# A hybrid encoder layer on eight cores: projections, triangles and index scores in another order

## The chip, the cores and the metric

The kernel runs on one Trainium2 chip, on 8 cores at once. Each core has its own engines: TensorE (PE in the profile; its weight loads are PEld), VectorE (DVE), ScalarE (ACT), GpSimd (POOL) and SyncE (SP), which mostly issues transfers (DMAs). Matmuls write to PSUM, from which DVE or ACT must read a result ("evacuate" it) before the place is used again. The metric is the device time of the slowest core, in microseconds. Times of before: 399.24 us median of three runs, 398.45 to 410.39.

## What is computed

One layer over 16 learned meta tokens and 512 tokens of width 1024. One input projection `p = LN(x) @ w_in` feeds two groups of heads; their outputs go through one output projection and a gated convolutional FFN. Cut to what matters:

```
h  = LN([meta, x])                      # T = 528 rows
p  = h @ w_in                           # columns: q 256, kv 128, index key 64, index weight 8 | r, k, v 512 each, decay 64, rate 64, gate 128
# A) attention with an index: 8 heads of 64
q, q_idx = rms(c_q) @ w_uq, rms(c_q) @ w_iq
k, v     = rms(c_kv) @ w_ukv
k_idx    = LN(k_idx_raw)
score    = sum_h relu(q_idx_h . k_idx) * w_idx_h
keep the 132 keys with the highest score (of those visible), softmax with a distance penalty, @ v
# B) RWKV-7: 8 heads of 64; for each token t
S = S * w_t + (S a_t) b_t^T + v_t k_t^T ;  y_t = S r_t
# then
x = LN(alpha * h + [ya, yb] @ w_out);  x = LN(alpha * x + (gelu(conv(gate)) * val) @ w_down)
```

## The kernel before

Each core computes 64 tokens of the output. The keys, values and the recurrence over all 528 rows are computed by every core, so there is no exchange between cores. For its own 64 tokens a core needs a window of 66 rows, whose r, query and gate columns are projected apart (`pw`).

The chunked form of the recurrence works on pairs of chunks of 64 tokens, five pairs (0 to 4). For each pair there is a triangular block matrix (`ba_p`, "triangles") whose 16 x 16 diagonal pieces are inverted for all pairs at once (`inv_n`, on DVE and POOL), after they went through memory and back (`blocks_in`, `blocks_out`); then, for each pair, transposes to tokens (`tk`), further triangles (`ka`, `br`), solves (`u0`, `nu`, `u`), and products that carry the state (`kx`, `qg`, `hy`, `zy`).

All engines have a program of their own, written by hand, and all of them walk one list of steps, `MIXERS` (made by `mixers()`): PE issues the matmuls of a step, DVE or ACT evacuates it in the same order, and semaphores tie them. `merged(a, b)` lays two lists into each other by the numbers of `WEIGHT`. Each step that writes PSUM takes the next of four slots, and `begin` waits for the step four places earlier to be evacuated. So the list decides for each engine what stands behind what. Its names, besides those above:

- `p_x`: a projection of 48 matmuls with the 528 rows (x: k0 to k3, wa, ki, v0 to v3, kv). Weights come in units of 512 KB into a ring of four places (`w_raw`); unit u is loaded by SP when unit u - 4 has been used. ACT makes a unit's high part (`w_hi`, L896), DVE, or POOL for `POOL_UNITS`, its low part (`w_lo`, L499), each into a ring of three. `pw` uses eight units raw (L1726).
- `kn_j`, `ft_j` (j 0 to 3): the norms of the rwkv keys, and the features of the triangles (`Aa`, `BT`, `KT`): seven operations on DVE (L1322 to L1334) and one on POOL (L814).
- `kmean`, `kvar`: the layer norm of the index keys (DVE, L1271 to L1279). `ssq`, `sskv`: the rms norms of queries and kv. `widx`, `qi`: index weights and queries. `ix_h`: index scores of a head, ACT takes the relu, DVE adds them into `SC`.
- `qp`, `kp`, `vp`: query, key and value projections of the attention.
- `top_k`: 17 rounds of a maximum of eight and their replacement in `SC` (DVE, L1303 and L1306). `EARLY_TOP` of them stand before the merged part.
- `S_h`, `E_h`, `V_h`, `T_h`, `O_h`: logits, exponentials, their sum, transposes and values of head h. PE works on S, T and O. `S_0` on DVE (L1414) needs the finished `SC`.

The order before, in the list's own words, from the features on:

```
... kn_0 kn_1 ft_0 p_v0 kn_2 ft_1 kn_3 ft_2 pw ft_3 pwT ba_0 ba_1 p_v1 rd ba_2 ba_3 p_kv ba_4 kmean ssq p_v2
kvar widx qi invb sskv inv0_0 p_v3 inv0_1 ix_0 ... ix_7 qp tk_0_0 inv_0 kp_0 ... inv_9 ka_2 bo br top_0 ... top_5
u0_1 top_6 nu_1 ... top_14 hy_1 top_15 top_16 zy_1 S_0 u_2 E_0 S_1 zy_2 V_0 E_1 tk_3_0 tk_3_1 S_2 ka_3 V_1 kx_2
T_0 u0_3 E_2 qg_2 S_3 V_2 nu_3 T_1 hy_2 O_0 ... zy_4 O_1 E_4 tk_4_0 tk_4_1 S_5 ka_4 kx_3 ...
```

Of the kernel before, what the change touches and what calls it, by code (L numbers as in the profile page):

```python
# [287 lines left out]
def layer(nc, x_rows, real, far, ln_in_g, ln_in_b, w_in, q_norm_g, w_uq, kv_norm_g, w_ukv, w_iq,  # L288
# [3 lines left out]
    with ExitStack() as ctx:  # L292
# [244 lines left out]
        def _(sp):  # L537
# [125 lines left out]

            for n in range(3):
                product(sp, f"vp_{n}")
            for n in range(NJ):
                product(sp, f"kp_{n}")
# [1423 lines left out]
```

## Time and profile before

| | |
|---|---|
| median of three runs | 399.24 us |
| the profiled execution | 399.19 us |
| its span (core 7, the slowest) | 397.5 us, granted clock 0.851 |
| spans of the eight cores | 382.4 to 397.5 us |
| PE busy | 327.9 us (83%) |
| DVE busy | 208.3 us (52%) |
| ACT busy | 126.0 us (32%) |
| POOL busy | 82.3 us (21%) |

1.7 us of the profiled execution lie outside the span. In 40 slices of the span, digits in tenths of busy time and of TensorE's full clock:

```
PE   0139999997689998994369799999975899999991
DVE  2989221499963399499989764332143103040303
PEclk9999989998969997799555699755599698999997
```

A slice is 9.9 us. Slices 20 to 22 (189 to 219 us) hold the rounds of `top`: PE is at 3 to 9 tenths, at a clock of 0.5. In slices 27 to 29 PE is full, and the clock is again 0.5. Where a row gives windows, the columns are: the stretch in us from the span's start, its length, then for PE, PEld, DVE, ACT and POOL the busy time and in brackets the number of instructions, then the granted clock of TensorE as a share of 2.4 GHz, the share of DMA and the GB/s moved.

### The profile page before, as it was taken

To read this page: it belongs to the slowest core of one execution; us is meant where nothing else is said; L and a number is where in the kernel's file an instruction comes from. 1 tells how busy PE (TensorE), PEld (TensorE's weight loads), DVE (VectorE), ACT (ScalarE), POOL (GpSimd) and SP (SyncE) were. 2 spreads that over 40 slices of the span, in tenths; PEclk is the share of its full clock that TensorE was granted. 3 is DMA by queue.
4 is the path that set the end of the run, shared out by engine and by line. 5 is a ranking of instruction groups with operands and counts; after the bars stand their busy time and mean duration, and the time that the engine had idled before them with its cause. 6 is when DMAs were issued, how large, how long until landed. Compare 5 with 4: busy or idle time off the path is not lost.

```text
span 397.5 us, 7465 instructions; the slowest of 8 cores (382.4 to 397.5 us)
## 1 busy us (share of the span) xinstructions
PE 327.9 (83%) x3082; PEld 228.8 (58%) x3082; DVE 208.3 (52%) x368; ACT 126.0 (32%) x233; POOL 82.3 (21%) x150
## 2 busy tenths in 40 slices
PE   0139999997689998994369799999975899999991
...
DVE  2989221499963399499989764332143103040303
...
PEclk9999989998969997799555699755599698999997
...
GB/s 189 246 134 71 255 53 88 2 0 91 248 60 29 134 15 1 303 229 53 184 209 127 0 4 47 317 320 184 197 0 341 201 260 336 324 364 239 0 0 26
DMA packets 41237, 58.46 MB, mean 147 GB/s; under 512 B 13518, under 2 KB 27619, under 8 KB 41205
## 3 DMA queue, kind: packets, MB, share of 16 engines
...
q14 instruction: 8, 0.07, 0.1%
...
## 4 chain that ended last, share of the span: by engine, by line
PE 43%; issue 24%; DVE 19%; ACT 5%; DMA 4%; POOL 4%; POOLq 0%; DVEq 0%; SPq 0%
PE slot L1606 34%; PE slot L1726 3%; DVE SC L1306 3%; DVE m L1303 2%; DMA xin<-x_rows 2%; PE slot L1689 2%; PE slot L1812 2%; DVE Xi L1399 2%; POOL h_tok L751 2%; DVE ptmp L1397 2%; DMA w_raw<-w_in 2%; POOL mv L740 1%; DVE TOK L1427 1%; DVE kiT L1273 1%; DVE tKv L1283 1%
## 5 line engine op out<-in xcount | busy, mean ns | idle before, releaser
L1606 PE MATMUL slot<-hT_hi,w_hi 128*128 128x264 f32 x176 | 53.0, 301 | 0.0
L1606 PE MATMUL slot<-hT_hi,w_lo 128*128 128x264 f32 x176 | 52.1, 296 | 0.0
L1606 PE MATMUL slot<-hT_lo,w_hi 128*128 128x264 f32 x176 | 52.1, 296 | 0.0
L871 POOL TENSOR_TENSOR row_rstd<-row_var,mhalf 128x2 f32<-128x2 f32 (+1 forms) x2 | 2.1, 1066 | 215.7 <-DVE row_var L1539 215.7
L1606 PEld LDWEIGHTS slot<-hT_hi,w_hi 128*128 128x128 f32 x176 | 35.6, 202 | 0.8 <-ACT csig L934 0.4
L1606 PEld LDWEIGHTS slot<-hT_lo,w_hi 128*128 128x128 f32 x176 | 35.6, 202 | 0.0
L1606 PEld LDWEIGHTS slot<-hT_hi,w_lo 128*128 128x128 f32 x176 | 35.5, 202 | 0.0
L1606 PE MATMUL slot<-TOK,N 32*32 32x64 f32 x352 | 21.5, 270 | 13.8 <-issue 10.1
L1639 PE MATMUL slot<-ident,h_tok 128*128 128x128 f32 (+1 forms) x32 | 7.2, 406 | 24.9 <-POOL h_tok L751 24.9
L1606 PEld LDWEIGHTS slot<-TOK,N 32*32 32x32 f32 x352 | 17.7, 141 | 15.1 <-issue 14.6
L499 DVE TENSOR_TENSOR w_lo<-w_raw,w_hi 128x1024 fp32r<-128x1024 f32 x9 | 12.5, 1386 | 19.2 <-ACT w_hi L896 19.0
L1571 DVE TENSOR_TENSOR tap_terms<-gbuf,parT 128x512 f32<-128x512 f32 (+1 forms) x6 | 3.6, 644 | 34.4 <-ACT gbuf L1152 34.4
L1639 PEld LDWEIGHTS slot<-ident,h_tok 128*128 128x128 f32 (+1 forms) x32 | 5.8, 224 | 25.9 <-issue 16.9
L1091 ACT ACTIVATE TOK<-slot 32x512 f32<-32x512 f32 x15 | 8.8, 588 | 34.1 <-PE slot L1606 34.1
L966 ACT ACTIVATE praw<-slot,parT 128x528 f32<-128x528 f32 x9 | 6.3, 701 | 34.5 <-PE slot L1606 27.4
L1726 PE MATMUL slot<-w_raw,h_win 128*68 128x512 f32 (+1 forms) x32 | 14.4, 603 | 2.9 <-DVE Aa L1322 2.0
L896 ACT ACTIVATE w_hi<-w_raw 128x1024 fp32r<-128x1024 f32 x11 | 11.6, 1051 | 16.0 <-DMA w_raw<-w_in 16.0
L814 POOL TENSOR_TENSOR Aa<-Aa,Pp 128x576 f32<-128x576 f32 x4 | 7.2, 1811 | 28.5 <-ACT Pp L1050 19.4
L1606 PE MATMUL slot<-diag,Pb 66*128 66x66 f32 (+2 forms) x80 | 12.7, 326 | 0.0
L1525 DVE SCALAR_TENSOR_TENSOR hx<-hx,slot 128x768 f32<-128x768 f32 (+1 forms) x2 | 1.6, 822 | 20.4 <-PE slot L1689 14.6
L1303 DVE MAX8 m<-SC 66x8 f32<-66x528 f32 x17 | 12.0, 706 | 0.5
L1159 ACT ACTIVATE g_rows<-slot 128x512 f32<-128x512 f32 (+1 forms) x3 | 1.7, 562 | 32.8 <-PE slot L1697 32.8
...
## 6 DMA issues: line engine op xcount, KB each, us to landing
w_raw<-w_in SPq DMA_DIRECT2D x11, 512.0 KB, 5.9
raw_keys<-w_ffn_up SPq DMA_DIRECT2D x9, 512.0 KB, 9.0
raw_keys<-w_ffn_down SPq DMA_DIRECT2D x7, 512.0 KB, 10.2
...
w_raw<-w_in SPq DMA_DIRECT2D x8, 256.0 KB, 2.7
w_raw<-w_out SPq DMA_DIRECT2D x4, 512.0 KB, 6.9
raw_parts<-w_out SPq DMA_DIRECT2D x4, 512.0 KB, 11.9
raw_pair<-w_ffn_up SPq DMA_DIRECT2D x4, 512.0 KB, 15.2
```

Of the source, the lines that this page charges most:

```text
L499: eng.tensor_tensor(lo, raw_weights(u), hi, ALU.subtract).then_inc(s("low_pool" if u in POOL_UNITS else "low"), 1)
L751: pool.tensor_tensor(v, v, xin[0:ROWS[i], i, :], ALU.add).then_inc(s("normed"), 1)
L896: A(weight_parts(u)[0], raw_weights(u), ACT.Copy).then_inc(s("high"), 1)
L1091: last = A(of_all(rows, p, 1), by_head(job, rows), ACT.Copy)
L1303: then(V.max(best[:, 0, :], sc))
L1306: then(V.match_replace(sc, best[:, int(taken < 8), :], sc, TAKEN))
L1397: then(V.tensor_tensor(new, N3[:, j + 1:BLK, j:j + 1].to_broadcast([r, w, c]), X3[:, j:j + 1, 0:c].to_broadcast([r, w, c]), ALU.mult))
L1399: last = V.tensor_tensor(X3[:, j + 1:BLK, 0:c], X3[:, j + 1:BLK, 0:c], new, ALU.add)
L1606: last = pe.matmul(dst, a, b, start=n == 0, stop=n == len(pairs) - 1)
L1639: last = pe.transpose(slot(job)[:, P * k:P * k + r], token_rows(i)[:, P * k:P * (k + 1)], ident[0:r, 0:r])
L1689: last = pe.matmul(slot(job)[OWN * b:OWN * (b + 1), 0:m], a, raw_weights(u)[:, m * b:m * (b + 1)], start=u == FIRST[job], stop=u == LASTU[ ...
L1726: last = pe.matmul(slot(job)[0:WB, cols], h_win[:, k, :], w[:, cols], start=k == 0, stop=k == KT_D - 1)
```

## The change

The list `MIXERS` is written in another order, with what the moves need:

- `pw` comes right behind `ft_0`. Inside it PE does `kn_2` before the third unit and `kn_3` before the fifth. `p_v0` moves from before `ft_1` to behind `ft_2`, and `p_v1` from among the triangles to behind `widx`.
- A new step `low` (DVE only) makes the low parts of v0 and kv between `ft_1` and `ft_2`.
- `kmean` and all triangles follow the features at once, with `rd` (r and its products) after `ba_1`; then come `p_kv`, `kvar`, `ssq`, `sskv`, `widx`.
- `p_v3` and `qp` go into the merged part with the inversion, whose first pieces so begin earlier; the eight `ix` steps move from before this part to behind it, where the inverses go through memory.
- `EARLY_TOP` is gone: all rounds of `top` are merged with the rwkv steps and the attention.
- SP: `wiq` is issued after unit 14 (v0), by SP instead of ACT, `wuq`, `wuk` and `wuv` after unit 15 (kv) instead of after unit 5. Two of the early loads of the output's weights (`raw_low`) move ahead of `blocks_out`; the gains wait for the index sum.
- ACT's high parts of v0 and kv come before the evacuation of the window's rows; the gate's sigmoid becomes a step of its own (`sg`) behind `p_v2`. The low part of unit 2 is DVE's (`POOL_UNITS`).
- `relu`, `wiq`, `kiT`, `qiT`, `Ti` and `Tp` lie elsewhere in memory, so that no wait for `decayed` is left ahead of `kvar`.

The order after, from the features on:

```
... kn_0 kn_1 ft_0 pw kn_2 ft_1 low kn_3 ft_2 p_v0 ft_3 pwT kmean ba_0 ba_1 rd ba_2 ba_3 ba_4 p_kv kvar ssq sskv
widx p_v1 qi inv0_0 p_v2 sg inv0_1 invb p_v3 inv_0 inv_1 qp tk_0_0 kp_0 ... inv_9 ka_2 bo br ix_0 ... ix_7 u0_1
top_0 nu_1 top_1 top_2 u_1 ... top_9 hy_1 top_10 top_11 zy_1 top_12 top_13 u_2 top_14 zy_2 top_15 top_16 tk_3_0
S_0 tk_3_1 E_0 ka_3 kx_2 S_1 V_0 u0_3 E_1 qg_2 S_2 V_1 nu_3 T_0 ... zy_4 S_4 V_3 tk_4_0 T_2 tk_4_1 ka_4 O_1 kx_3 ...
```

The diff, cut to its core:

```diff
@@
-EARLY_TOP = 6
+
+KN_IN_WINDOW = {2: 2, 4: 3}
...
@@ def mixers():
-    steps += all_of("pow")
-    steps += [("kn", 0), ("kn", 1), ("ft", 0)] + projections("v0") + [("kn", 2), ("ft", 1), ("kn", 3), ("ft", 2)]
-    steps += [("pw",), ("ft", 3), ("pwT",), ("ba", 0), ("ba", 1)] + projections("v1") + [("rd",), ("ba", 2), ("ba", 3)]
-    steps += projections("kv") + [("ba", 4), ("kmean",), ("ssq",)] + projections("v2")
-    steps += [("kvar",), ("widx",), ("qi",), ("invb",), ("sskv",), ("inv0", 0)] + projections("v3") + [("inv0", 1)]
-    steps += all_of("ix", HEADS) + [("qp",)]
+    steps += all_of("pow") + [("kn", 0), ("kn", 1), ("ft", 0), ("pw",), ("kn", 2), ("ft", 1), ("low",), ("kn", 3), ("ft", 2)]
+    steps += projections("v0") + [("ft", 3), ("pwT",), ("kmean",)] + all_of("ba", 2) + [("rd",)] + all_of("ba", 5)[2:]
+    steps += projections("kv") + [("kvar",), ("ssq",), ("sskv",), ("widx",)] + projections("v1") + [("qi",), ("inv0", 0)]
+    steps += projections("v2") + [("sg",), ("inv0", 1), ("invb",)]
     inversion = [("inv", n) for n in range(len(INV_PIECES))]
     first_pairs = stage(0) + stage(1) + solve(0) + turn(0) + stage(2) + [("bo",), ("br",)]
-    steps += merged(merged(first_pairs, all_of("kp") + all_of("vp", 3)), inversion)
+    rest = projections("v3") + [("qp",)] + merged(first_pairs, all_of("kp") + all_of("vp", 3))
+    steps += merged(rest, inversion) + all_of("ix", HEADS)
...
-    return steps + TOP[:EARLY_TOP] + merged(rwkv, TOP[EARLY_TOP:] + attention())
+    return steps + merged(rwkv, TOP + attention())
...
-POOL_UNITS = [0, 2]
+POOL_UNITS = [0]
@@ SP
             for u in range(2, FIRST_OUT):
                 load_unit(u)
-                if u == 5:
+                if u == 14:
+                    sp.dma_start(wiq, w_iq[0].rearrange("(k p) n -> p k n", p=P)).then_inc(s("w_index"), 16)
+                if u == 15:
                     sp.dma_start(wuq, w_uq[0].rearrange("(k p) n -> p k n", p=P)).then_inc(s("w_low"), 16)
...
+            for n in range(3):
+                product(sp, f"vp_{n}")
+            for n in range(NJ):
+                product(sp, f"kp_{n}")
+            product(sp, "qp")
+            load_units(RAW + RAW_PARTS, RAW_LOW)
+
             sp.wait_ge(s("inverted"), 1)
...
+            sp.wait_ge(s("index_sum"), HEADS)
             sp.wait_ge(s("normed_vector"), len(VECTOR_TILES))
@@ ACT
+
+            def gate_inputs():
                 act.wait_ge(s("window_shifted"), 2)
                 A(sgd[:, 0:WIN], sgd[:, 0:WIN], ACT.Sigmoid).then_inc(s("gate_in"), 1)
...
-                act.wait_ge(s("decayed"), NJ)
-                act.dma_start(wiq, w_iq[0].rearrange("(k p) n -> p k n", p=P)).then_inc(s("w_index"), 16)
@@ DVE
             for kind, *which in MIXERS:
                 if kind == "p":
                     low_parts(due(f"p_{which[0]}"))
-                if kind == "pwT":
+                if kind == "low":
                     low_parts(due("pw"))
@@ PE, the window's projection
                 for k in range(KT_D):
+                    if k in KN_IN_WINDOW:
+                        j = KN_IN_WINDOW[k]
+                        begin(f"kn_{j}")
+                        key_norms(f"kn_{j}", j)
                     arrived, count = raw_arrival(FIRST[job] + k)
```

How the instructions stand on the engines is shown at three places. The first is DVE among the features: `Aa`, `BT`, `KT` are one `ft` step, `w_lo` is the low part of a weight unit. Before, from the end of `ft_2` to the start of the shift of the window's rows:

```order
L1334 TENSOR_TENSOR KT<-KT,csig 128x576 [waits bonus_keys]
L1322 SCALAR_TENSOR_TENSOR Aa<-KT,parT,slot 128x576 [waits slot1_written]
L1325 TENSOR_SCALAR BT<-aT,parT 128x576 [waits slot0_emptied]
L1326 SCALAR_TENSOR_TENSOR KT<-BT,KT 128x576 [waits vector_step]
L1327 TENSOR_SCALAR tw<-KT,parT 128x66 [waits vector_step]
L1329 SCALAR_TENSOR_TENSOR BT<-Aa,aT 128x576 [waits slot1_emptied]
L1332 TENSOR_TENSOR BT<-BT,csig 128x576 [waits decay,kk_used]
L1334 TENSOR_TENSOR KT<-KT,csig 128x576 [waits bonus_keys]
L499 TENSOR_TENSOR w_lo<-w_raw,w_hi 128x1024 [waits high,prepped]
L499 TENSOR_TENSOR w_lo<-w_raw,w_hi 128x1024 [waits high]
L1247 TENSOR_TENSOR win_shift<-slot,parT 128x272 [waits queries_read]
```

After, from the end of `ft_1` to the start of `ft_3`:

```order
L1335 TENSOR_TENSOR KT<-KT,csig 128x576 [waits bonus_keys]
L499 TENSOR_TENSOR w_lo<-w_raw,w_hi 128x1024 [waits high] x2
L1323 SCALAR_TENSOR_TENSOR Aa<-KT,parT,slot 128x576 [waits slot0_written]
L1326 TENSOR_SCALAR BT<-aT,parT 128x576 [waits slot3_emptied]
L1327 SCALAR_TENSOR_TENSOR KT<-BT,KT 128x576 [waits vector_step]
L1328 TENSOR_SCALAR tw<-KT,parT 128x66 [waits vector_step]
L1330 SCALAR_TENSOR_TENSOR BT<-Aa,aT 128x576 [waits slot0_emptied]
L1333 TENSOR_TENSOR BT<-BT,csig 128x576 [waits decay,kk_used]
L1335 TENSOR_TENSOR KT<-KT,csig 128x576 [waits bonus_keys]
L499 TENSOR_TENSOR w_lo<-w_raw,w_hi 128x1024 [waits high]
L1323 SCALAR_TENSOR_TENSOR Aa<-KT,parT,slot 128x576 [waits slot1_written]
L1326 TENSOR_SCALAR BT<-aT,parT 128x576 [waits slot0_emptied]
```

Low parts that stood behind `ft_3` stand between the features: two (v0, kv) behind `ft_1` and one (v1) behind `ft_2`; each waits for ACT's high part (`high`).

The second is DVE at the end of the rounds of `top`: `m` and `SC` are a round, `Z` is zy_1's state, `Lb` and `nmax` are S_0, `KA` is ka_3, and the `TOK` row behind it is kx_2. Before:

```order
L1303 MAX m<-SC 66x8 [waits vector_step]
L1306 MATCH_REPLACE SC<-m,SC 66x528 [waits vector_step]
L1303 MAX m<-SC 66x8 [waits vector_step]
L1305 COPY m<-m 66x4 [waits vector_step]
L1306 MATCH_REPLACE SC<-m,SC 66x528 [waits vector_step]
L1308 TENSOR_SCALAR SC<-SC 66x528 [waits vector_step]
L1309 TENSOR_TENSOR SC<-SC,dist 66x528 [waits vector_step]
L1480 TENSOR_TENSOR Z<-slot,wad 128x256 [waits slot2_written,slot1_emptied,vector_step]
L1484 TENSOR_TENSOR Z<-Z,PL 128x256 [waits slot2_emptied]
L1414 SCALAR_TENSOR_TENSOR Lb<-SC,slot 66x528 [waits shifted,slot3_written]
L1416 TENSOR_REDUCE nmax<-Lb 66x1 [waits slot3_emptied]
```

After:

```order
L1304 MAX m<-SC 66x8
L1307 MATCH_REPLACE SC<-m,SC 66x528 [waits vector_step]
L1304 MAX m<-SC 66x8 [waits vector_step]
L1306 COPY m<-m 66x4 [waits vector_step]
L1307 MATCH_REPLACE SC<-m,SC 66x528 [waits vector_step]
L1309 TENSOR_SCALAR SC<-SC 66x528 [waits vector_step]
L1310 TENSOR_TENSOR SC<-SC,dist 66x528 [waits vector_step]
L1415 SCALAR_TENSOR_TENSOR Lb<-SC,slot 66x528 [waits shifted,slot2_written,vector_step]
L1417 TENSOR_REDUCE nmax<-Lb 66x1 [waits slot2_emptied]
L1360 TENSOR_TENSOR KA<-slot,mask 128x512 [waits slot1_written,slot0_written]
L1428 TENSOR_TENSOR TOK<-TOK,slot 128x4x128 [waits slot1_written]
```

The state products' evacuations are no longer behind the last round (they stand before it), and ka_3 and kx_2 come right behind S_0.

The third is PE ahead of tk_3: `kT,qT` is an S step, `TOK,N` a solve (u_2), `Z,GT` a zy step, and `ident` the first transposes of tk_3. Before:

```order
L1606 MATMUL slot<-kT,qT 66x512 [waits slot3_emptied]
L1606 MATMUL slot<-kT,qT 66x16
L1606 MATMUL slot<-TOK,N 32x64 [waits slot0_emptied]
L1606 MATMUL slot<-TOK,N 32x64 x15
L1606 MATMUL slot<-kT,qT 66x512 [waits slot1_emptied]
L1606 MATMUL slot<-kT,qT 66x16
L1606 MATMUL slot<-Z,GT 64x64 [waits state,slot3_emptied,slot2_emptied]
L1606 MATMUL slot<-Z,GT 64x64 x7
L1812 MATMUL slot<-ident,Aa 128x128 [waits prepped,shifted,decayed,slot3_emptied]
L1812 MATMUL slot<-ident,BT 128x128
L1812 MATMUL slot<-ident,KT 128x128
```

After:

```order
L1607 MATMUL slot<-TOK,N 32x64 [waits slot0_emptied,slot3_emptied]
L1607 MATMUL slot<-TOK,N 32x64 x15
L1607 MATMUL slot<-Z,GT 64x64 [waits state,slot3_emptied,slot0_emptied]
L1607 MATMUL slot<-Z,GT 64x64 x7
L1820 MATMUL slot<-ident,Aa 128x128 [waits prepped,shifted,decayed,slot1_emptied]
L1820 MATMUL slot<-ident,BT 128x128
L1820 MATMUL slot<-ident,KT 128x128
L1820 MATMUL slot<-ident,VY 128x128
L1820 MATMUL slot<-ident,Aa 128x128
```

S_0 and S_1 stood ahead of zy_2 and tk_3; now S_0 stands between the two halves of tk_3, and S_1 behind kx_2.

## Rows read from the trace of the kernel before

**Rows 1.** The cores: span and mean granted TensorE clock.

```profile
core 4: 382.7 us, clock 0.888
```

**Rows 2.** The chain that ended last, in time: start, us, what.

```profile
102.53 6.41 DMA w_raw<-w_in
...
108.96 1.06 ACT w_hi L896
```

**Rows 3.** Windows, core 7: length; PE, PEld, DVE, ACT, POOL busy; PEclk; DMA; GB/s.

```profile
82.21:88.35 6.14, 6.14 (x51) 6.00 (x50) 6.04 (x9) 6.01 (x14) 0.00 (x1) 1.00 0.00 0
88.28:89.53 1.25, 1.25 (x9) 0.70 (x8) 1.25 (x2) 1.25 (x4) 1.18 (x1) 1.00 0.00 0
89.53:91.56 2.03, 0.00 (x0) 0.00 (x0) 2.03 (x3) 2.00 (x5) 0.64 (x1) 1.00 0.00 0
91.56:95.00 3.44, 3.44 (x6) 1.13 (x7) 3.34 (x5) 0.30 (x1) 1.35 (x2) 0.59 0.02 5
95.00:102.50 7.50, 7.50 (x20) 2.53 (x18) 7.40 (x9) 0.00 (x0) 3.37 (x2) 0.96 0.77 211
106.80:111.00 4.20, 0.04 (x1) 0.07 (x2) 3.52 (x3) 2.92 (x3) 0.73 (x1) 0.79 1.12 298
111.92:113.89 1.97, 1.97 (x50) 1.85 (x49) 1.35 (x5) 1.74 (x3) 0.00 (x0) 0.50 0.00 0
155.31:158.99 3.68, 3.68 (x18) 3.65 (x18) 3.44 (x9) 0.88 (x2) 3.21 (x7) 0.50 0.01 3
164.68:182.97 18.29, 17.70 (x248) 12.46 (x248) 16.70 (x49) 9.48 (x14) 8.29 (x23) 1.00 0.56 198
```

**Rows 4.** Timeline of DVE: start, us, engine line op out<-in.

```profile
102.58 0.80 DVE L1322 SCALAR_TENSOR_TENSOR Aa<-KT,parT,slot 128x576 f32<-128x576 f32 x1
...
106.28 1.87 DVE L1334 TENSOR_TENSOR KT<-KT,csig 128x576 f32<-128x576 f32 x1
...
108.19 1.22 DVE L499 TENSOR_TENSOR w_lo<-w_raw,w_hi 128x1024 fp32r<-128x1024 f32 x1
...
137.19 0.70 DVE L1271 TENSOR_SCALAR relu<-slot 64x528 f32<-64x528 f32 x1 [2.98 <-PE slot L1606]
...
145.61 0.55 DVE L1279 TENSOR_SCALAR kiT<-kiT,parT 64x528 f32<-64x528 f32 x1
...
187.85 0.71 DVE L1303 MAX8 m<-SC 66x8 f32<-66x528 f32 x1
...
215.79 0.71 DVE L1303 MAX8 m<-SC 66x8 f32<-66x528 f32 x1
...
217.33 0.71 DVE L1303 MAX8 m<-SC 66x8 f32<-66x528 f32 x1
...
219.54 0.70 DVE L1309 TENSOR_TENSOR SC<-SC,dist 66x528 f32<-66x528 f32 x1
```

**Rows 5.** Windows of core 7, second half; columns as in rows 3.

```profile
221.31:225.20 3.89, 3.89 (x30) 3.77 (x31) 3.55 (x8) 2.12 (x5) 0.00 (x0) 0.50 0.00 0
227.25:240.71 13.46, 13.46 (x296) 11.27 (x288) 9.35 (x21) 6.39 (x19) 0.00 (x0) 1.00 0.01 3
228.29:229.43 1.14, 1.14 (x15) 1.07 (x14) 1.10 (x4) 0.00 (x0) 0.00 (x0) 1.00 0.05 14
234.79:235.59 0.80, 0.80 (x18) 0.73 (x14) 0.47 (x1) 0.64 (x2) 0.00 (x0) 1.00 0.00 0
242.60:252.00 9.40, 9.30 (x223) 7.69 (x222) 4.76 (x10) 3.92 (x11) 0.00 (x0) 1.00 0.54 174
253.00:286.28 33.28, 33.28 (x400) 29.67 (x402) 8.32 (x24) 8.35 (x29) 0.00 (x0) 0.50 0.76 259
263.96:265.99 2.03, 2.03 (x14) 1.91 (x13) 1.57 (x5) 0.00 (x0) 0.00 (x0) 0.50 1.00 317
```

**Rows 6.** DMA issues: out<-in engine op xcount, KB each, median us to landing.

```profile
w_raw<-w_in SPq DMA_DIRECT2D x11, 512.0 KB, 5.9
...
wuk<-w_ukv SPq DMA_DIRECT2D x1, 256.0 KB, 6.9
```

More of the change, by code:

```diff
@@ L369, in layer @@
         assert end["win_shift"] <= end["y_root"]
-        relu, wiq, kiT, qiT = lay(end["Rw"], relu=(2, T), wiq=(2, 512), kiT=(T,), qiT=(NJ, WIN))
+        relu, wiq, kiT, qiT = lay(SIZE - 4440, relu=(2, T), wiq=(2, 512), kiT=(T,), qiT=(NJ, WIN))
         Pp, key_sq = lay(end["Rw"], Pp=(NJ, NCH * (CH + 1)), key_sq=(NJ, TP))
-        assert end["qiT"] <= end["vtok"] and end["key_sq"] <= end["vtok"]
+        assert end["key_sq"] <= end["vtok"]
         key_norm = Aa[:, NJ - 1, :]
@@ L396, in layer @@
         wgate = wlora
-        gains, gains_q, hx, half_mean, quarter_mean, signs, sums, means = lay(
-            SIZE - 4440, gains=(4, OWN_COLS), gains_q=(2, QUART), hx=(ROW_COLS,), half_mean=(P,), quarter_mean=(P,),
-            signs=(2, 3), sums=(2, 6), means=(2, 6))
+        gains, gains_q, hx, Ti, Tp, half_mean, quarter_mean, signs, sums, means = lay(
+            SIZE - 4440, gains=(4, OWN_COLS), gains_q=(2, QUART), hx=(ROW_COLS,), Ti=(256,), Tp=(256,),
+            half_mean=(P,), quarter_mean=(P,), signs=(2, 3), sums=(2, 6), means=(2, 6))
+        assert end["qiT"] <= end["hx"]
         row_var, row_rstd = lay(end["means"], row_var=(2,), row_rstd=(2,))
@@ L661, in _ @@
                     sp.dma_start(gains_q[rows, k, :], v[:, cols].to_broadcast([BLK, QUART])).then_inc(s("gains"), 16)
[L664 to L667, printed above, removed]
-            product(sp, "qp")
-            load_units(RAW + RAW_PARTS + RAW_INV, RAW_LOW)
             for half in range(2):
@@ L1008, in keys @@
                 if n == 0:
-                    act.wait_ge(s("index_sum"), HEADS)
+                    act.wait_ge(s("decayed"), NJ)
                 evacuate(f"kp_{n}", halves(kT[:, n, :]), banks(f"kp_{n}", HALF))
@@ L1116, in without_state @@
                 empties(last, job)
-            mine = {"p": projected, "pw": window_rows, "pwT": window_queries, "ssq": query_roots, "sskv": value_roots, "kmean": key_squares, "kvar": key_roots,
+            mine = {"p": projected, "pw": window_rows, "pwT": window_queries, "sg": gate_inputs, "ssq": query_roots, "sskv": value_roots, "kmean": key_squares, "kvar": key_roots,
                     "widx": head_weights, "qi": index_queries, "qp": queries, "kp": keys, "vp": values_made,
@@ L1663, in projection, with projection_half @@
             def projection(job, name):
+                for b in range(2):
+                    last = projection_half(job, b)
+                end_job(last, job)
+            def projection_half(job, b):
                 u = FIRST[job]
@@ L1670, in projection @@
                 pairs = in_parts(pairs)
-                for b in range(2):
-                    if job == f"p_{PROJ[0]}":
-                        for i in ((0, 1, 2), (3, 4))[b]:
-                            evacuated(pe, f"hT{i}")
-                    last = mm(slot(job)[:, 512 * b:512 * b + HALF], [(w, v[:, HALF * b:HALF * (b + 1)]) for w, v in pairs])
-                end_job(last, job)
+                if job == f"p_{PROJ[0]}":
+                    for i in ((0, 1, 2), (3, 4))[b]:
+                        evacuated(pe, f"hT{i}")
+                return mm(slot(job)[:, 512 * b:512 * b + HALF], [(w, v[:, HALF * b:HALF * (b + 1)]) for w, v in pairs])
             def arrived_unit(u):
@@ L1952, in _ @@
                 kind, *which = step
-                if kind in mine and step != FIRST_STATE:
+                if kind in mine and step != FIRST_STATE and not (kind == "kn" and which[0] in KN_IN_WINDOW.values()):
                     begin(name_of(step))
```

8 lines of the change are left out of this document (3 added, 5 removed).

## The prediction

> **What bounds the kernel now.** I read the cores first, then the chain that ended last, then windows with the granted clock, then single rows. The slowest core, 7, has a span of 397.5 us at clock 0.851 (the table of the profile); core 4 runs the same program in 382.7 us at 0.888 [rows 1]. So the clock that TensorE (PE) is granted is worth as much here as any wait, and each step below is asked twice: when does it run, and at which clock. The program of core 7 falls into three parts.
>
> Up to the block matrices (about 188 us) PE and VectorE (DVE) take turns. The chain runs from the window rows' matmuls into a weight transfer, 102.53 to 108.94 [rows 2], because v1's raw weights could only be asked for late; PE stands idle meanwhile and the triangles after it run at clock 0.50 [rows 3]. DVE ends ft_3 at 108.15 (KT row) and then waits too [rows 4].
>
> From 187.85 to 220.24 DVE selects the top keys, 17 rounds with rwkv evacuations between them [rows 4]. PE waits for it and runs at clock 0.5 (the table's slices). DVE alone bounds this stretch.
>
> From 227.25 to 286.28 PE is never waiting for long: 13.46 us at full clock, then a further stretch, then 33.28 us busy of 33.28 at 0.50 [rows 5]. There the clock sets the time. One T job takes 1.14 us at clock 1.00 and 2.03 at 0.50, a factor of 1.78 [rows 5].
>
> **The change, step by step** (core 7's times; the sum is made against the profiled run, 399.19 us, with its span of 397.5 and 1.7 outside).
>
> *Window projection.* It starts where p_v0 starts now, 82.2 [rows 3], at full clock. Five units in the 7.50 us window make 1.5 each [rows 3]; eight are 12, and kn_2 and kn_3, now among them, 1.25 as a pair, like the two after p_v0 [rows 3], so it ends near 95.5. Five units and both kn are done at 91.05; only then may the load of v0, four units later in the ring, be issued. The chain waits 6.41 for such a unit [rows 2]; I take 5.9, the landing of a unit without a rival behind it [rows 6]: 97.0. wiq and kv's own unit follow on the same queue, 3.4 more at 1.6 to 1.8 each (298 GB/s [rows 3] is 1.8 for 512 KB): 100.4.
>
> *VectorE's new waits.* The low parts of v0 and kv now stand between ft_1 and ft_2 on DVE, v1's between ft_2 and ft_3. Behind the waiting low part are ft_2 and ft_3 on DVE, hence all triangles on PE. v0's high part takes 1.06 on ScalarE (the size of its row in the chain [rows 2]), its low part 1.22 [rows 4]; kv's come at 101.5 and 102.7. ft_1 ended 97.1, so DVE has lost 5.6 us, of which 2.4 is work moved ahead and 3.2 is waiting. ft_2 then takes 5.5, to 108.2 (ft_3 is 102.58 to 108.15 in the trace, 5.57 [rows 4]). v1's load stands behind wuq and the two halves of the kv up-projection: wuk, 256 KB, took 6.9 us to land, more than 512 KB of w_raw [rows 6], so I count each half as 512 KB: 7.3 us after kv, 107.7. High 108.8, low 110.0; ft_3 takes 5.57: **115.6 instead of 108.15**. Bound below: if loads come 3 us sooner DVE waits for nothing and ft_3 ends at 112; above: queueing at 6.2 us per unit gives 118.
>
> *What PE does then.* p_v0 runs 99.3 to 105.5, a few small jobs follow, and PE idles about 7 us until ft_3. In the trace an idle PE loses the clock: after 2.03 us of nothing to do, 89.53 to 91.56, the next 3.44 us read 0.59 [rows 3]. So the triangles cost half-clock prices, ba_0 and ba_1 1.97 together [rows 3], all five 5.9: 121.5. p_kv 7.1 (6.14 at full clock [rows 3], 0.9 more until it has risen) and kvar 1.1: 129.7. kvar's norm on DVE is 137.19 to 146.16, 8.97 [rows 4]; PE covers it with ssq, sskv, widx and p_v1, to 137.7, and DVE is through, ssq included, at 139.8. The cover misses 2.1. qi, sixteen matmuls like qp (3.68 at half clock [rows 3], so 2.0): 141.8; p_v2 and p_v3 6.14 each: 154.1; qp 2.0: 156.1; the first transposes, key product and triangle 3.7 (158.99 to 164.68 now, at half clock): 159.8. The merged block 17.7 busy [rows 3]: 177.5 against 182.97 now. The eight ix jobs, which stood before it, come now: 8.6 and the last sum on DVE 1.4: **top starts 187.5 against 187.85**. The inverses' way through memory is hidden under ix. What the front gains it pays back; net -0.35. The inversion, w_uq and the sigmoid's table load, moved past p_v2, cost nothing: they lie under two projections of 12 us; without that cover the load would cost its 1.3.
>
> *Top and after.* All 17 rounds keep their length; the rwkv evacuations between them are the same, but zy_1 and zy_2, 0.86 each (two operations of 0.43), stand before the end instead of behind it. 187.5 + 32.4 (187.85 to 220.24 [rows 4]) + 1.7 = **221.6 against 220.24**. PE cannot use this wait as before: S_0's evacuation, which S_1 needs, comes on DVE behind top_16, and is 0.7 long (as wide as the operation at 219.54 [rows 4]), so S_1 starts at 222.3. But all that stood between 221.31 and 228.36, zy_2, tk_3, ka_3, kx_2, is then done: zy_1's evacuation ends five rounds and zy_2 ahead of 221.6, at 1.54 a round (215.79 to 217.33), 1.3 more for the last and its tail [rows 4], so about 211.8. From there zy_2 1.1, tk_3_0 1.7, S_0 2.0, tk_3_1 1.7 at half clock reach 218.3, ka_3 and kx_2 221 at half and 220 at full clock. What followed 228.36 thus starts, with S_1 and S_2 (each about a T's 1.14) moved into it, at 222.3: the end of this part is 222.3 + 2.3 + 57.9 = 282.5 against 286.28, if the clock is what it was. **The order as such gives 3.8 us.**
>
> *The clock.* In 221.31 to 225.20 zy_2 and sixteen transposes are a solid run of 30 instructions at 0.50, after which it rises: 227.25 to 240.71 runs at 1.00 [rows 5], with T, S, u0, qg right behind without a pause. After the change this run is broken by S_0 and by ka_3's wait for zy_2's evacuation, and, if the clock has risen by 217, PE is through at about 220 and idles 2.3 us until S_1. The trace has such a pause, 2.03 us, and half clock behind it [rows 3]. There the dense window projection raised it again; here the mixed small jobs follow, and on core 7 33.28 us of those, unbroken, stay at 0.50 [rows 5]. I take half clock from S_1 to tk_4. That piece is 13.46 less kx_2's 1.1, plus S_1 and S_2 2.3, less one T (1.14) and one O (0.80) that the new order puts behind [rows 5]: 12.7 at full clock, times 1.78 is 22.6: 244.9. The transposes of tk_4 raise the clock again (4.7 us with the T between them): 249.6. What follows is the present 242.60 to 286.28, 43.7, plus that O, 0.8: 294.1 against 286.28, **+7.8**. The rest, bound by PE and weight transfers, is unchanged. 399.2 + 7.8 = 407.0.
>
> Its own range: the stretch after tk_4 may keep full clock less long (+4) or longer than now (-3), and the front's bounds give -3.6 to +2.4, as top waits for it: 401 to 413.
>
> Weighed against this: the Trainium skill, "TensorE: Matmul & The Clock Gate", Part 4: PE-mode transpose, says that the full clock does not engage for transposes, as they do not count as busy in the same way. This case's trace speaks against it, since the clock rises in the run of tk_3's transposes.
>
> **Rivals.**
> *Clock kept* (the 3.8 us stay). For it: S_1 and what follows are dense once started, and every core's pause is only as long as its DVE is late. Against it: the 2.03 us pause; and the slowest of eight cores counts, so all must keep it. 399.2 - 3.8 = 395.4. If the clock then falls as long after its rise as now, a few us earlier in the program, it is up to 399. It decides if PE's pause before S_1 is under 1 us or the clock has not to rise first.
>
> *Early front.* The loads of v0 and kv land before DVE needs them, so that ft_3 ends at 110 to 112 and PE's idle gap shrinks; it decides from 3 us sooner on. Then top starts 4 to 5 us sooner, and with the clock kept 391. For it: the window's pieces are light (211 GB/s in 95 to 102.5 [rows 3]). Against it: the ring of four forbids an earlier issue.
>
> *Full clock through the attention* (faster). Core 4 has 0.888 and 382.7 us [rows 1]. If every core kept full clock to the end of the part, 33.28 becomes 18.7 at the factor 1.78, and the run 395.4 - 14.6 = 381. It takes all eight cores.
>
> *Half clock lasts past tk_4* (slower). If tk_4's transposes, now split by T_2, do not raise it, the first 9.40 us after 242.60 [rows 5] take 16.7: 407.0 + 7.3 = 414. For it: the run is shorter than tk_3's with zy_2 before it. Against it: at 221.31 such a run did raise it. The page's rule on transposes would make this the rule rather than the exception: no rise with tk_3 or tk_4 at all, and 414. By this trace it has a small chance.
>
> **How the numbers follow.** Half clock from S_1 to tk_4 0.54, about half of it beyond 2%: slower 0.27, same 0.27. Clock kept 0.20, same. Early front 0.06, half of it faster. Full clock through the attention 0.09, faster. Half clock past tk_4 0.11, slower. 2% are about what a measurement of this kernel can tell from no change; the bounds are 391.2 and 407.2. Faster 0.12, same 0.50, slower 0.38. The range 391 to 415 leaves out the full-clock case, the lower half of the early front, and the upper end of the last. The likeliest case's own is 401 to 413.
>
> **What the new profile would show.** Right: DVE idle about 3 us in all before the low parts among the features, released by w_hi; KT of ft_3 ending near 115.6; the triangles at 0.50; the first MAX at 187.5; PE's first S after DVE's Lb row at about 222.3, idle ahead of it, and clock 0.50 from there to tk_4. Wrong: low parts without idle time ahead of them (early front); the first MAX over 3 us from 187.5 (a term of the front mis-sized); clock 1.00 in the 13 us after S_1, which takes 9.9 us off; or a clock near 0.50 that lasts beyond tk_4.

## The result

| | before | after |
|---|---|---|
| median of four runs | 404.81 us | 415.54 us |
| lowest | 398.45 us | 414.47 us |
| profiled execution | 399.19 us | 415.82 us |
| slowest core of it | core 7, 397.5 us, clock 0.851 | core 2, 413.9 us, clock 0.824 |

The change made the kernel slower: the ratio is 1.041, 95% interval 1.0363 to 1.0457. (Some executions of any kernel here run at a lower clock on one die and take some per cent longer; they are left out of every ratio and every range of times below, and medians that hold them are high.) The forecast was 407.0 us, 391 to 415.

The profile after begins with the cores (the span, the mean granted clock):

```profile
core 2: 413.9 us, clock 0.824
core 3: 407.9 us, clock 0.834
core 4: 405.8 us, clock 0.841
core 7: 407.6 us, clock 0.834
```

No core is quick any more: cores 3 and 4, which had 382 to 383 us before, lose 25.5 and 23.1. The page's slices of core 2:

```profile
PE   0139999995759699998576899999997499999991
DVE  2889120693893980996699852333113400322303
PEclk9999999998859889996555655855559799999997
```

A slice is 10.3 us. The clock is at 0.5 or 0.6 from slice 19 to 30, with one slice of 0.8 between; before, slices 24 to 26 read 0.9, 0.9 and 0.7.

To see where the time went, four points were read in every core's timeline: the end of ft_3 (KT on DVE), the first round of top (first MAX), the end of top, and the first matmul of the output projection (L1689 before, L1693 after). Times in us:

| | ft_3 ends | top starts | top ends | output projection | top, length | behind top |
|---|---|---|---|---|---|---|
| forecast (core 7) | 115.6 | 187.5 | 221.6 | 294.1 | 34.1 | 72.5 |
| before, core 7 | 108.15 | 187.85 | 220.24 | 286.21 | 32.4 | 66.0 |
| after, core 7 | 113.59 | 186.50 | 223.63 | 298.84 | 37.1 | 75.2 |
| before, core 2 | 107.52 | 186.10 | 218.49 | 284.70 | 32.4 | 66.2 |
| after, core 2 | 118.53 | 195.34 | 231.65 | 306.36 | 36.3 | 74.7 |
| before, all cores | 105.5-108.6 | 181.7-187.9 | 214.1-220.2 | 271.5-286.2 | 32.4 | 57.5-66.2 |
| after, all cores | 113.6-118.5 | 185.3-195.3 | 222.7-231.7 | 297.5-306.4 | 36.0-38.8 | 73.9-76.4 |

Three terms stand out: the front, on slow cores; 4 to 6 us inside top; and 8 to 16 us behind it.

**The front.** The timeline of DVE on core 2 answers to [rows 4]; in brackets is the idle time ahead and what ended it:

```profile
94.10 1.85 DVE L1335 TENSOR_TENSOR KT<-KT,csig 128x576 f32<-128x576 f32 x1
100.08 1.22 DVE L499 TENSOR_TENSOR w_lo<-w_raw,w_hi 128x1024 fp32r<-128x1024 f32 x1 [4.13 <-ACT w_hi L899]
103.37 1.22 DVE L499 TENSOR_TENSOR w_lo<-w_raw,w_hi 128x1024 fp32r<-128x1024 f32 x1 [2.07 <-ACT w_hi L899]
...
111.54 1.22 DVE L499 TENSOR_TENSOR w_lo<-w_raw,w_hi 128x1024 fp32r<-128x1024 f32 x1 [1.46 <-ACT w_hi L899]
```

DVE waits 7.7 us ahead of three low parts (4.7 to 7.7 over the cores). The chain that ended last, between 93 and 112 us, answers to [rows 2]:

```profile
94.20 2.50 SPq L600
...
96.75 1.06 SPq L603
...
97.85 3.33 SPq L603
...
101.22 9.21 DMA w_raw<-w_in
...
110.45 1.06 ACT w_hi L899
```

v1's unit waited for SP's queue to issue wuq, wuk and wuv (2.50, 1.06 and 3.33 us) and then for its own transfer. The chain takes this way on cores 2 and 4; on the other six it goes through an earlier load of the same ring, of 7.0 to 9.2 us. Windows of core 2 (columns as in [rows 3]) show what PE did with it, and what came of the index scores:

```profile
96.77:101.45 4.68, 0.00 (x1) 0.03 (x1) 1.22 (x1) 1.06 (x1) 0.00 (x0) 0.91 0.98 273
111.66:118.67 7.01, 0.00 (x0) 0.03 (x1) 6.87 (x9) 1.37 (x4) 2.94 (x2) 0.68 0.01 4
118.67:123.20 4.53, 4.53 (x145) 4.41 (x145) 4.46 (x12) 1.59 (x2) 0.00 (x0) 0.50 0.03 5
142.15:145.80 3.65, 3.65 (x17) 3.65 (x18) 3.62 (x2) 0.00 (x0) 2.76 (x12) 0.50 0.00 0
187.58:193.74 6.16, 6.16 (x16) 2.29 (x16) 3.07 (x5) 1.82 (x3) 0.00 (x0) 0.64 0.27 48
```

Idle 4.7 and 7.0 us, then the triangles and later qi at clock 0.50. The last four ix jobs begin only at 187.58, when a transfer lands. The transfers of 178 to 190 us on core 2 (KB each, median us to landing):

```profile
raw_low<-w_ffn_up SPq DMA_DIRECT2D x2, 512.0 KB, 7.3
blocks_out<-Xi SPq DMA_DIRECT2D x1, 512.0 KB, 7.0
kiT<-kiT ACTq DMA_DIRECT2D x1, 132.0 KB, 7.1
```

The two raw_low loads, moved to this place, were issued at 180.31, the copy of the index keys at 180.21 and blocks_out at 182.81. Over the cores the copy landed in 5.6 to 7.1 us and blocks_out in 5.4 to 7.0; in the kernel before it was 2.2 to 2.3 and 2.6 to 2.8. The first four ix jobs of core 2 ran at clock 1.00, the last four, behind 1.04 us without work, at 0.64 on average: the eight took 11.3 us there and 8.0 on core 7.

**Inside top.** DVE on core 7 at the first rounds:

```profile
187.32 0.69 DVE L1307 MATCH_REPLACE8 SC<-m,SC 66x528 f32<-66x528 f32 x1
192.01 1.37 DVE L1428 TENSOR_TENSOR TOK<-TOK,slot 32x512 f32<-32x512 f32 x2 [4.00 <-PE slot L1607]
```

After one round DVE waits 4.00 us for nu_1: PE started u0_1 at 186.75, behind the transfers of the inverses, which SP issued from 182.89 on, and both solves ran 1.9 us each. Before, six rounds stood there.

**Behind top.** Windows of core 7, which answer to [rows 5]:

```profile
214.00:220.97 6.97, 6.97 (x100) 5.42 (x100) 6.66 (x15) 2.52 (x3) 0.00 (x0) 0.74 0.00 0
220.97:224.42 3.45, 0.01 (x1) 0.00 (x0) 3.25 (x8) 0.81 (x1) 0.00 (x0) 1.00 0.02 5
224.42:247.54 23.12, 23.12 (x239) 16.68 (x239) 10.69 (x22) 7.26 (x20) 0.00 (x0) 0.50 0.00 1
247.54:252.96 5.42, 5.42 (x31) 5.09 (x31) 1.72 (x4) 1.58 (x4) 0.00 (x0) 0.50 0.01 3
252.96:263.00 10.04, 10.04 (x226) 8.97 (x226) 4.59 (x10) 3.88 (x10) 0.00 (x0) 0.84 0.79 281
264.00:298.84 34.84, 34.84 (x405) 30.09 (x400) 8.89 (x24) 8.67 (x31) 0.00 (x0) 0.50 0.66 214
```

The clock rises at about 217.6, ahead of the second half of tk_3 (0.74 as a mean of the first window), is 1.00 through a pause of 3.45 us until S_1, and 0.50 from S_1 to tk_4, 23.12 us long. It rises again 2 us behind tk_4's last transpose, at about 255.1, and falls 7 us later. On core 2 the pause is 1.31 us and the clock falls all the same, after it.

### The profile page after: what moved, and what is told of

It reads as the page before. It is cut to its first block, busy times and chain, and to the rows that moved or that the text cites. A ratio compares the mean times of both kernels' runs of the same rounds, so it can differ in the third digit from the quotient of the medians.

```text
span 413.9 us, 7476 instructions; the slowest of 8 cores (405.8 to 413.9 us)
## 1 busy us (share of the span) xinstructions
PE 339.8 (82%) x3082; PEld 241.3 (58%) x3082; DVE 208.1 (50%) x369; ACT 125.5 (30%) x233; POOL 73.4 (18%) x149
## 4 chain that ended last, share of the span: by engine, by line
PE 47%; issue 23%; DVE 13%; DMA 7%; POOL 4%; ACT 2%; SPq 2%; POOLq 0%; DVEq 0%; ACTq 0%
PE slot L1607 40%; DVE SC L1307 3%; DVE m L1304 3%; DMA xin<-x_rows 3%; PE slot L1734 2%; DMA w_raw<-w_in 2%; PE slot L1693 2%; PE slot L1820 2%; POOL h_tok L754 2%; DMA kiT<-kiT 2%; POOL mv L743 1%; SPq L603 1%; DVE kiT L1274 1%; DVE TOK L1428 1%; PE slot L1640 1%
## 5 line engine op out<-in xcount | busy, mean ns | idle before, releaser
L1607 PE MATMUL slot<-hT_lo,w_hi 128*128 128x264 f32 x176 | 53.0, 301 | 0.0
L1607 PEld LDWEIGHTS slot<-hT_hi,w_hi 128*128 128x128 f32 x176 | 36.3, 206 | 5.7 <-issue 5.3
L1607 PE MATMUL slot<-TOK,N 32*32 32x64 f32 x352 | 24.4, 296 | 6.9 <-DVE TOK L1428 4.3
L1607 PEld LDWEIGHTS slot<-TOK,N 32*32 32x32 f32 x352 | 20.1, 158 | 8.3 <-issue 7.8
L499 DVE TENSOR_TENSOR w_lo<-w_raw,w_hi 128x1024 fp32r<-128x1024 f32 x10 | 13.7, 1383 | 20.6 <-ACT w_hi L899 20.6
L969 ACT ACTIVATE praw<-slot,parT 128x528 f32<-128x528 f32 x9 | 6.3, 700 | 34.1 <-PE slot L1607 34.1
L1607 PE MATMUL slot<-kT,qT 64*66 64x512 f32 (+1 forms) x32 | 14.9, 601 | 1.3 <-DVE Lb L1415 1.3
L1607 PE MATMUL slot<-diag,Pb 66*128 66x66 f32 (+2 forms) x80 | 15.3, 373 | 0.0
L884 ACT ACTIVATE TOK<-slot 128x1024 f32<-128x1024 f32 (+1 forms) x10 | 10.1, 1023 | 16.3 <-PE slot L1820 16.3
L1607 PEld LDWEIGHTS slot<-diag,Pb 66*128 66x128 f32 (+2 forms) x80 | 14.1, 279 | 0.5 <-issue 0.2
L1415 DVE SCALAR_TENSOR_TENSOR Lb<-SC,slot 66x528 f32<-66x528 f32 x8 | 5.6, 699 | 16.8 <-PE slot L1607 16.8
## 6 DMA issues: line engine op xcount, KB each, us to landing
raw_parts<-w_out SPq DMA_DIRECT2D x4, 512.0 KB, 11.3
```

Source lines behind the costliest of these rows:

```text
L499: eng.tensor_tensor(lo, raw_weights(u), hi, ALU.subtract).then_inc(s("low_pool" if u in POOL_UNITS else "low"), 1)
L884: empties(A(dst, src, func, **kw), job)
L1607: last = pe.matmul(dst, a, b, start=n == 0, stop=n == len(pairs) - 1)
```

## The experiments

Each kernel ran beside the kernel before on the same chip. The ratios are to the kernel before, with their 95% interval. The first four are the changed kernel with one part, or three, taken back.

**Low loads later.** The two raw_low loads go behind the transfers of the inverses.

```diff
-            for n in range(3):
-                product(sp, f"vp_{n}")
...
-            load_units(RAW + RAW_PARTS, RAW_LOW)
             sp.wait_ge(s("inverted"), 1)
...
+            for n in range(3):
+                product(sp, f"vp_{n}")
...
+            load_units(RAW + RAW_PARTS, RAW_LOW)
             load_units(RAW + RAW_PARTS + RAW_LOW, RAW_INV)
```

> The changed kernel, with the two raw_low loads issued after the inverses again. Theory (waits add up): the copy of the index keys lands in about 2.3 us instead of 7.1 and blocks_out in 2.6 instead of 5.7 to 7.0; on core 2 the idle gap inside ix goes, and VectorE's wait for nu_1 (3.2 to 4.0 us) shrinks to under 1; the rounds of top start 5 us sooner on core 2: 411 against 415.5. Rival (only the clock counts): the two waits shrink, but the half clock from S_1 on stays and swallows it: within 1 us of 415.5.

Ratio 1.0346 (1.0301 to 1.0392), runs of 409.5 to 412.6 us. blocks_out lands in 2.6 to 3.0 us and the key copy in 3.3 to 4.3, so the copy has still not all of its 2.2 to 2.3 back. On core 1, the slowest:

```profile
blocks_out<-Xi SPq DMA_DIRECT2D x1, 512.0 KB, 2.6
...
kiT<-kiT ACTq DMA_DIRECT2D x1, 132.0 KB, 3.6
```

DVE's wait for nu_1 falls from 2.9-5.6 to 0.4-1.9 us (under 1 was expected) and top lasts 33.5 to 35.0 us instead of 36.0 to 38.8. On core 2 top starts 9.1 us sooner, but its ft_3 also ended 5.1 us sooner in this execution, which is not this edit's doing. The stretch behind top stays at 70 to 76 us. So the wait for nu_1 was for the most part made by these two loads; the price in time, 0.6% or some 2.5 us, is no more than the two intervals together can carry, and it is the profile that shows the mechanism.

**Six early rounds.** The rounds of top are placed as before: six ahead of u0_1, and so S_0 and S_1 ahead of zy_2 and tk_3.

```diff
-    return steps + merged(rwkv, TOP + attention())
+    return steps + TOP[:EARLY_TOP] + merged(rwkv, TOP[EARLY_TOP:] + attention())
```

> The changed kernel, with six rounds of top before u0_1 as before, so that S_0 and S_1 stand ahead of zy_2 and tk_3 again. Theory: VectorE does not wait for nu_1 (4.0 us less on core 7), and TensorE's clock rises with tk_3 and stays at 1.00 for some 20 us behind it, as before; the stretch from the end of top to the output projection takes 66 us instead of 75. 415.5 less 10 is about 405. Rival (the clock falls for another reason than the pause ahead of S_1): half clock again within 10 us of tk_3, and only the 4 us of nu_1: about 411.

Ratio 1.0111 (1.0072 to 1.0149), runs of 400.8 to 402.1 us. Top lasts 32.4 us on all cores, with 0.84 us of waiting for nu_1 as in the kernel before, and behind top it takes 59.0 to 68.2 us instead of 74 to 76. The largest single term, about 12 us (1.041 less 1.011, of 398), is in the order behind the first round.

**Low parts later.** v0's and kv's low parts come behind ft_2, v1's behind ft_3.

```diff
-... ("ft", 1), ("low",), ("kn", 3), ("ft", 2)]
-    steps += projections("v0") + [("ft", 3), ("pwT",), ...
+... ("ft", 1), ("kn", 3), ("ft", 2), ("low",), ("ft", 3)]
+    steps += projections("v0") + [("pwT",), ...
```

> The changed kernel, with the low parts of v0 and kv behind ft_2 and that of v1 behind ft_3. Theory: ft_3 ends at 110 to 112 on all cores instead of 113.6 to 118.5, TensorE's idle gap ahead of the triangles shrinks from 7 us to about 2 to 4, and the rounds of top start 3 to 6 us sooner on the slow cores: 410 to 412. Rival (the norm of the index keys or the loads of v1, v2 and v3 bound it next): ft_3 ends sooner, top does not start more than 1 us sooner: 415.

Ratio 1.0321 (1.0274 to 1.0368), runs of 409.5 to 411.4 us. DVE waits 0 to 2.8 us for the low parts instead of 4.7 to 7.7; ft_3 ends at 106.7 to 112.4, and top starts at 181.9 to 187.7 instead of 185.3 to 195.3. On core 5, for instance, ft_2 now ends before the low parts, and these follow one another without a wait between them:

```profile
97.06 1.84 DVE L1335 TENSOR_TENSOR KT<-KT,csig 128x576 f32<-128x576 f32 x1
98.82 2.35 DVE L499 TENSOR_TENSOR w_lo<-w_raw,w_hi 128x1024 fp32r<-128x1024 f32 x2
```

The slowest start moved by 7.6 us, the time by about 3.5: the stretch behind top and the wait for nu_1 (3.1 to 5.4) stayed.

**All three.**

> All three edits together. Theory: the terms add, 4 + 10 + 4 less than 415.5, so about 397 to 400, at or below the kernel before. Rival (they share one wait): no more than the largest single one, about 405.

Ratio 0.9975 (0.9942 to 1.0007), runs of 394.3 to 397.0 us: no difference from before. The terms add as far as the intervals, half a per cent to either side each, can tell: 0.6, 0.9 and 3.0% taken singly, 4.4% together. The first two of the experiments both shorten the wait for nu_1, so a small overlap is not excluded. Nothing of the loss is left over, and the rest of the change (window projection first, v1 to v3 and the index scores moved) is worth nothing measurable by itself. Top starts at 181.9 to 185.8, against 181.7 to 187.9 before.

**The kernel before without early rounds.** The same part from the other side: the kernel before, with `TOP[:EARLY_TOP]` gone.

> The kernel before with one part of the change alone: no rounds of top ahead of u0_1, all merged with the rwkv steps and the attention (the same order behind top as in the changed kernel). Theory (the new order of this part costs by itself): VectorE waits for nu_1, here longer than the 3 to 4 us of the changed kernel, as the inverses come only 5 us after the first round could start (10 us), and the stretch from the end of top to the output projection takes 74 to 75 us instead of 66: 15 to 18 slower than before. Rival (the order is harmless without the new front): within 1% of before, with 66 us for the stretch.

Ratio 1.0464 (1.038 to 1.0548), runs of 415.4 and 416.0 us. DVE's wait for nu_1 is 7.9 to 9.3 us,

```profile
197.46 1.38 DVE L1426 TENSOR_TENSOR TOK<-TOK,slot 32x512 f32<-32x512 f32 x2 [9.32 <-PE slot L1605]
```

and behind top it takes 73.9 to 76.5 us on seven cores and 66.5 on core 7. This one line, alone, costs as much as the whole change. The new front hid a part of the wait (ix fills the inverses' way), and, as the stretch behind top is as long with either front, none of what the clock costs.

**Extra matmuls in the pause.** The changed kernel, with PE given something to do between kx_2 and S_1. The products go to an unused part of a slot and are not read.

```diff
+                    if step == ("S", 1):
+                        for _ in range(20):
+                            mm(slot("kx_2")[:, 640:768], [(ident[:, 0:P], ident[:, 0:P])])
                     begin(name_of(step))
```

> The changed kernel with 20 extra matmuls (identity by identity, 128 columns, into an unused part of a PSUM slot) between kx_2 and S_1, in TensorE's pause; about 2.2 us at full and 4.3 at half clock. Theory (the pause costs the clock): the clock stays at 1.00 for some 20 us behind S_1, the stretch from the end of top to the output projection takes 66 us or less instead of 75: 9 us less than the changed kernel. Rival (the mixed small jobs lose it anyway): the clock falls within 5 us of S_1 all the same, 74 us, and the filler costs up to 2 us.

Ratio 1.0185 (1.0122 to 1.0248), runs of 404.1 to 405.1 us, where the changed kernel itself took 412.4 to 413.6 on that chip. On core 7, windows:

```profile
224.00:228.00 4.00, 4.00 (x46) 3.93 (x43) 3.29 (x5) 1.21 (x3) 0.00 (x0) 0.95 0.00 0
228.00:250.00 22.00, 22.00 (x415) 17.66 (x417) 13.26 (x29) 10.07 (x27) 0.00 (x0) 1.00 0.15 49
252.00:290.31 38.31, 38.31 (x454) 33.44 (x451) 10.34 (x27) 9.36 (x34) 0.00 (x0) 0.50 0.69 227
```

22 us at 1.00 where there were 23 at 0.50. The stretch behind top is 54.4 to 65.6 us on all cores, the filler included. Did the 20 matmuls keep the clock, or did they raise it? On core 3 the clock is at 1.00 before they start (they run from 220.77 to 225.50). Windows of this core, here

```profile
217.40:221.00 3.60, 3.60 (x78) 2.85 (x77) 3.43 (x9) 2.36 (x3) 0.00 (x0) 1.00 0.02 5
225.50:247.90 22.40, 22.40 (x442) 18.05 (x443) 14.97 (x32) 11.87 (x33) 0.00 (x0) 1.00 0.24 82
```

and in the changed kernel:

```profile
221.50:224.70 3.20, 0.03 (x2) 0.00 (x0) 3.03 (x7) 0.83 (x1) 0.00 (x0) 1.00 0.03 5
225.20:248.00 22.80, 22.80 (x236) 16.42 (x237) 10.68 (x22) 7.26 (x20) 0.00 (x0) 0.50 0.00 1
```

In both the clock had risen with zy_2, tk_3 and S_0; with the pause filled it stays, with the pause open it is gone at its end. On seven of the eight cores it had risen before the first extra matmul, on core 1 during them. So the cause of the half clock behind S_1 is the pause, not the mixed small jobs: these keep a clock that is high, for some 20 us. The filler is dearer than expected: it takes 4.73 us at full clock, not 2.2, and so holds S_1 back by 1.0 to 4.4 us.

**The same with the mended front.** First with the 20 matmuls, low parts and raw_low loads later:

> The changed kernel's order behind top, with the low parts later, the raw_low loads later and the filler of the run before. Theory: front as in the run with all three edits (top at 182 to 186), VectorE's wait for nu_1 about 1 us, 66 us or less behind top: 397 to 400. Rival: 74 us behind top, 405 to 407.

Two runs took 391.0 and 392.4 us, where before took 394.8 to 399.0 on that chip; that is too few for a ratio, and some 5 us under what was expected. Behind top it takes 55.4 to 62.8 us. All eight cores had the clock at 1.00 before the extra matmuls began. Once more:

> Low parts later, raw_low loads later, the 20 extra matmuls ahead of S_1, once more and with an interval. Both theories: 391 to 394, 1 to 2% below the kernel before.

One run, 394.4 us (before 394.7 to 398.7). The kernel may be some 1% faster than before; that isn't settled. Then without the 20 matmuls, which tells whether the pause still matters when the front is short:

> The same without the 20 extra matmuls. Theory (the pause costs the clock, whatever the front): 74 to 75 us from the end of top to the output projection again, and about 10 us more than with them: 402 to 404. Rival (with the mended front the pause is too short to matter): under 66 us for this stretch, 390 to 394.

Ratio 1.0201 (1.0158 to 1.0243), runs of 403.4 to 405.5 us. Behind top it takes 73.4 to 76.5 us. Core 7:

```profile
216.00:220.00 4.00, 2.80 (x56) 2.04 (x50) 3.83 (x8) 2.15 (x3) 0.00 (x0) 0.88 0.01 4
220.00:224.00 4.00, 4.00 (x68) 2.81 (x67) 3.12 (x7) 2.47 (x6) 0.00 (x0) 0.55 0.00 0
224.00:240.00 16.00, 16.00 (x167) 12.54 (x166) 6.41 (x14) 4.42 (x14) 0.00 (x0) 0.50 0.01 2
```

A pause of 1.2 us in all, at 216 to 220, and 27 us of half clock behind it, to 247.7. 20 matmuls that compute nothing are worth about 10 us: 403.4 to 405.5 without them against 394.4 with them, one run, side by side; and 73.4 to 76.5 us behind top against 55.4 to 62.8.

**More extra matmuls.** 12 more ahead of each of S_4 to S_7, in their own slots.

```diff
                     begin(name_of(step))
+                    if kind == "S" and which[0] in (4, 5, 6, 7):
+                        for _ in range(12):
+                            mm(slot(name_of(step))[:, 640:768], [(ident[:, 0:P], ident[:, 0:P])])
```

> With the 20, and 12 more of them ahead of each of S_4, S_5, S_6 and S_7 (1.3 us each at full, 2.6 at half clock). Theory (dense 128-row matmuls keep or raise the clock among the mixed small jobs): the clock no longer falls at about 250, the stretch takes some 52 us plus 5 of filler: 57 to 58 on all cores, and no more than 388. Rival (bursts of this length do not hold it): the clock falls as before, the filler costs 5 to 10 us: 397 to 402.

Ratio 0.9839 (0.9783 to 0.9895), runs of 389.5 to 390.2 us: 1.1 to 2.2% faster than the kernel before. Windows of core 3 in the profiled execution (403.9 us; cores 0, 1, 4 and 5 lost their time behind this part):

```profile
216.00:248.00 32.00, 32.00 (x523) 27.29 (x519) 18.85 (x40) 12.61 (x32) 0.00 (x0) 1.00 0.22 73
248.00:252.00 4.00, 4.00 (x88) 3.79 (x90) 2.02 (x4) 1.53 (x6) 0.00 (x0) 0.82 1.02 327
252.00:277.80 25.80, 25.80 (x444) 23.05 (x436) 8.81 (x24) 8.19 (x31) 0.00 (x0) 0.96 0.79 267
```

On all eight cores the clock dips at about 250. It is back at 1.00 between 254 and 257.2, during the third of the four bursts, and stays there to 284 at least, where most cores of the kernels so far were at half clock up to the output projection. The stretch takes 59.0 to 62.7 us, filler included, which is 1 to 6 more than expected: the dip is not avoided, and a burst of 12 takes 2.94 us at full clock and 3.6 to 5.0 around the dip, not 1.3 and 2.6. So what the 48 matmuls give back in clock they take in time, for all that is shown: with the 20 alone the stretch was 55.4 to 62.8 us and the runs 391.0, 392.4 and 394.4, too few to compare. 388 us at most had been expected.

**The changed kernel again**, beside these on one chip:

> The changed kernel once more, beside the others on one chip. Every theory: 4.1% above the kernel before, 75 us from the end of top to the output projection, VectorE's wait for nu_1 3 to 5.6 us.

Ratio 1.0393 (1.034 to 1.0447), 412.85 us median; 73.7 to 74.9 us behind top, waits for nu_1 of 3.3 to 5.9 us. The first measurement holds.

## Why the prediction missed

The forecast of 407.0 us, 2% slower, pointed the right way but was too small: 415.5 us measured, 0.5 above the range, a change of 4.1%, where "within 2%" had been given 0.50 and "slower" 0.38. The profiled execution ended 8.8 us above the forecast. On core 2, which set its time, this is made up of:

- ft_3: 2.9 us later (118.5 against 115.6).
- from ft_3 to the first round of top: 4.9 more (76.8 against 71.9), 2.7 of them in the eight ix jobs (11.3 against 8.6).
- the rounds of top: 2.2 more (36.3 against 34.1).
- behind top: 2.2 more (74.7 against 72.5).
- the rest, which was held to be unchanged: 3.7 less (107.5 against 111.2). No step foresaw this; without it the miss would be larger. The last 0.2 to 0.3 are rounding and time outside the span.

By the prediction's own steps:

*Window projection and loads: right in kind, sizes off.* The window took 14.8 us on core 2 (82.0 to 96.8), foretold 13.3 (82.2 to 95.5): kn_2 and kn_3 take 1.2 each, where 1.25 was taken for the pair, and the units 0.5 more in all. DVE waited ahead of the low parts, released by w_hi, as said, but for 4.7 to 7.7 us where about 3 was foretold. On core 7 ft_3 ended at 113.6, foretold 115.6, and that is in part luck: the window started there at 79.7, 2.5 us earlier than foretold. On core 2 (118.5) v1's unit landed at 110.45 where 107.7 was foretold; in its chain stand 6.9 us in which SP issued wuq, wuk and wuv, which the sum by bytes left out.

*Triangles at half clock, kvar's norm not covered, top's start on core 7: right in kind.* The triangles ran at 0.50; top started at 186.5, foretold 187.5. That this is so close is again in part luck, as errors cancel on core 7: the triangles took 4.5 us (foretold 5.9) and p_kv 6.3 (7.1), but PE waited 3.6 ahead of qi (2.1), and qi ran at half clock in 3.7 (2.0).

*"The inverses' way through memory is hidden under ix" and "the rwkv evacuations between them are the same": wrong.* This is the failed step. The raw_low loads were named among the edits ahead of the prediction, but no term of the sum priced them; with them blocks_out took 5.4 to 7.0 us instead of 2.6 to 2.8, and the key copy, on core 2, 7.1 instead of 2.2, so that half of the ix jobs, under which the way was to be hidden, waited themselves and then ran at a lower clock. And with one round instead of six ahead of nu_1, nothing covers what is left. Measured: 2.9 to 5.6 us of DVE's time (0.84 before) in the middle of the stretch that DVE alone bounds, of which the first experiment takes 2.9 back on average. On core 2 the two together, 2.7 in ix and 2.3 in top, are over half of the 8.8 us.

*The clock: the mechanism was right.* PE is through with kx_2 at 220.97 (foretold 220 to 221), S_1 starts at 224.42 (foretold 222.3), half clock from there to tk_4, 23.12 us (foretold 22.6), and it rises again behind tk_4. The pause is its cause, as the runs with and without filler show. What was taken too lightly is what follows: the clock was back for 7 us only, and 252.96 to 298.84 took 45.9 us where 44.5 were foretold. Altogether 75.2 behind top against 72.5.

*The choice of core.* All was worked out on core 7, the slowest before. After the change it has 407.6 us of span, which with 1.7 would be 409.3, inside the range; core 2 has 6.3 us more. Its front had the later loads, and an idle gap in ix. Which core is the slowest changes from run to run: it was core 2, 6 and 4 in three runs of the changed kernel. Where the new order hangs on transfers, which differ from core to core (ft_3 spreads over 4.9 us after and 3.1 before), the slowest core is the one with the latest loads, and its time has to be priced.

*The rivals.* "Clock kept" did not come in the changed kernel and came exactly when the pause was filled. "Early front" did not come: every core waited ahead of the low parts. "Half clock past tk_4" gave 414, closest by number, but not by its mechanism: the clock did rise behind tk_4. The Trainium skill, "TensorE: Matmul & The Clock Gate", Part 4: PE-mode transpose, says that the full clock does not engage for transposes. The clock rose on core 7 at 217.6, after a zy job, eight of tk_3's transposes and the start of one S, and again at 255.1, behind tk_4's sixteen with a T among them. So this kernel's traces speak against it, though other matmuls stood beside the transposes each time.
